# Convolution of the context columns on GpSimd, head mixes in pairs

### What is the reference?

```python
def conv_mixer(x, buf, w_in, dw_w, dw_b, ln_g, ln_b, w_out):
    a, gl, z = jnp.split(x @ w_in, 3, axis=-1)
    u_all = jnp.concatenate([buf, a * jax.nn.sigmoid(gl)], axis=1)
    c = depthwise_causal_conv(u_all, dw_w)            # width 31, one filter per channel
    c = layer_norm(c + dw_b, ln_g, ln_b)
    return (jax.nn.silu(c) * jax.nn.silu(z)) @ w_out, u_all[:, -30:]

def dilated_attn_mixer(x, kv_bufs, p0, w_in, w_out):
    # groups (window, dilation) = (128, 1), (512, 4), (2048, 16), each with own q, k, v of 16 heads
    # query t sees t, t-d, ..., t-W of its group; the three softmaxes merge by their denominators
    ...
    return (merged_heads * jax.nn.silu(z)) @ w_out, new_kv
```

### What does the change do?

The context columns leave `convolve`, `taps` and `conv_out`; GpSimd computes them from one product of 31 x 48 per partition and a tree of sums. `u_rep` becomes 374 columns wide instead of 566. Heads are mixed in pairs, channels on the partitions, so that the transposes of the output go away and the reciprocal of each softmax's sum is spread by a small matmul. There are 7 fillers instead of 20, the first attention unit takes its `y_hi` products as soon as `y_hi` is there, the last output units are split by k, and the last four cache copies wait for the last weights.

```diff
-FILL = (6, 14)
+FILL = (3, 4)
-NREP = M0 + NM + SHIFTS * (PACKS - 1)
+NREP = NM + SHIFTS * (PACKS - 1)
+CTX_STEPS = 7
-COPY1_AT = {1, 5, 9, 55, 57, 59, 61, 70, 73, 76, 77, 78, 79, 80, 81, 83}
+COPY1_AT = {1, 5, 9, 55, 57, 59, 61, 70, 73, 76, 78, 80}
-OUT_TICK = {5: 0, 9: 1, 13: 2, 17: 3}
+OUT_TICK = {2 * j + 3: j for j in range(KC)}
+GATES = ((0, 1), (2, 3), (4, 5), (6,), (7,))
...
-            copy_next(len(COPIES))
+            for left in range(3, -1, -1):
+                sp.wait_ge(hi_done, UNITS - left)
+                copy_next(1)
...
                 for m in range(PACKS):
-                    for at, size, x0, step in ((0, NM, M0, 1), (NM, NCTX, CTX0, CLASSES)):
-                        x = slice(x0 + SHIFTS * m, x0 + SHIFTS * m + (size - 1) * step + 1, step)
-                        for g in range(GROUPS):
-                            mm = pe.matmul(conv_bank(j)[g * IB:(g + 1) * IB, at:at + size], bands[:, j % 2, g, m, :],
-                                           u_rep[:, j % 2, g, x], start=m == 0 and at == 0, stop=m == PACKS - 1 and at > 0)
+                    for g in range(GROUPS):
+                        mm = pe.matmul(conv_bank(j)[g * IB:(g + 1) * IB, 0:NM], bands[:, j % 2, g, m, :],
+                                       u_rep[:, j % 2, g, SHIFTS * m:SHIFTS * m + NM], start=m == 0, stop=m == PACKS - 1)
...
+                    if r == 0:
+                        pe.wait_ge(y_hi_done, k + 1)
+                        at = slice(c * HALF, (c + 1) * HALF)
+                        for x, w in ((y_hi, w_hi), (y_hi, w_lo), (y_lo, w_hi)):
+                            if x is y_lo:
+                                pe.wait_ge(y_lo_done, k + 1)
+                            ...
...
-            def mix(h):
-                pe.wait_ge(pt_out, h + 1)
...
+            def mix(j):
+                pe.wait_ge(pt_out, 2 * j + 2)
...
                 for at, (g, col, n) in enumerate(PT_CHUNKS):
-                    v = v12[:, g - 1, cols] if g else v0[0:n, at, cols]
-                    mm = pe.matmul(o_cols(h), probsT[0:n, h % 2, at, :], v, start=at == 0, stop=at == NPT - 1)
+                    for par in range(2):
+                        h = 2 * j + par
+                        cols = slice(h * HD, (h + 1) * HD)
+                        v = v12[:, g - 1, cols] if g else v0[0:n, at, cols]
+                        mm = pe.matmul(o_cols(j)[par * HD:(par + 1) * HD, :], v, probsT[0:n, par, at, :],
+                                       start=at == 0, stop=at == NPT - 1)
...
-            project_out(6)
-            project_out(7)
+            project_out(6, (0,))
+            project_out(7, (0,))
+            project_out(6, (1,))
+            project_out(7, (1,))
...
+            def context(j):        # GpSimd
+                pool.wait_ge(u_done, 2 * j + 2)
+                if j == 0:
+                    pool.wait_ge(vec_in, 16)
+                else:
+                    pool.wait_ge(ctx_tap, CTX_STEPS * j)
+                step = lambda op: op.then_inc(ctx_tap, 1)
+                row = u_in[:, j, CTX0:NU]
+                x = bass.AP(row.tensor, row.offset, [list(row.ap[0]), [1, W], [CLASSES, NCTX]])
+                step(pool.tensor_tensor(prod[:, 0:W, :], x, vec[:, j, 0:W].unsqueeze(2).to_broadcast([P, W, NCTX]), ALU.mult))
+                pool.wait_ge(ctx_tap, CTX_STEPS * j + 1)
+                step(pool.tensor_tensor(prod[:, 0:15, :], prod[:, 0:15, :], prod[:, 16:31, :], ALU.add))
+                for i, n in enumerate((8, 4, 2, 1)):
+                    pool.wait_ge(ctx_tap, CTX_STEPS * j + 2 + i)
+                    step(pool.tensor_tensor(prod[:, 0:n, :], prod[:, 0:n, :], prod[:, n:2 * n, :], ALU.add))
+                pool.wait_ge(ctx_tap, CTX_STEPS * j + 6)
+                pool.wait_ge(xy_lo_done, j + 1)
+                step(pool.tensor_tensor(res[:, j, C_CTX:C_OWN], prod[:, 0, :], vec[:, j, V_DWB:V_DWB + 1].to_broadcast([P, NCTX]),
+                                        ALU.add))
...
             def conv_out(j):
-                dve.wait_ge(tap, 2 * (j + 1) * DVE_TAPS)
+                dve.wait_ge(tap, (j + 1) * DVE_TAPS)
+                dve.wait_ge(ctx_tap, CTX_STEPS * (j + 1))
...
-                dve.tensor_tensor(r[:, C_CTX:C_OWN], a[:, NM:NM + NCTX], c[:, NM:NM + NCTX], ALU.add)
```

More of the change, by code:

```diff
@@ L233, in build @@
             bands = sb("bands", [P, 2, GROUPS, PACKS, IB], where=lay0)
-            acc = sb("acc", [P, 2, NM + NCTX], where=lay0)
+            acc = sb("acc", [P, 2, NM], where=lay0)
             sg = sb("sg", [P, 2, NX], where=lay0)
@@ L237, in build @@
             ident_rep = sb("ident_rep_sb", [P, IB], where=lay0)
-            spare = sb("spare", [P, 256], where=lay0)
+            prod = sb("prod", [P, W + 1, NCTX], where=lay0)
+            spare = sb("spare", [P, 352], where=lay0)
             x_hi = sb("x_hi", [P, KC, NX], F32R, lay0)
@@ L278, in build @@
             mask_p = sb("mask_p_sb", [P, NS], where=lay1)
-            o_tok = sb("o_tok", [P, D], where=lay1)
+            o_part = sb("o_part", [P, KC, NOWN], where=lay1)
+            share_T = sb("share_T", [P, 2, NOWN], where=lay1)
             y_tok = sb("y_tok", [P, D], where=lay1)
@@ L329, in build @@
         tap = sem("tap")
+        ctx_tap = sem("ctx_tap")
         bands_done = sem("bands_done")
@@ L356, in build @@
         res_done = sem("res_done")
+        y_hi_done = sem("y_hi_done")
         y_done = sem("y_done")
@@ L388, in build @@
         o_out = sem("o_out")
-        ot_done = sem("ot_done")
+        weighted = sem("weighted")
         mid_done = sem("mid_done")
@@ L467, in build, with o_cols @@
         PAIRS = KC // 2
-        def o_cols(h):
-            return B[2][0:NOWN, h % 4 * HD:(h % 4 + 1) * HD]
+        def o_cols(j):
+            return B[2][:, j % 2 * NOWN:(j % 2 + 1) * NOWN]
         tick_slot = {i: r for r, i in HEAD_AT.items()}
@@ L477, in keys_taken @@
             return max(i + 1 for s, i in STRIP.items() if s[0][0] == "k" and new_slot[i] < slot)
-        def ot_bank(u):
-            return B[7]
+        SHARE_COLS = slice(NPT * NOWN, (NPT + 1) * NOWN)
         users = [(r, 0, ("y", h), yt_out, h + 1) for r, h in YTURN_AT.items()]
@@ L487, in build @@
         users += [(r, 4, ("value", t), value_out, t + 1) for r, t in VALUE_AT.items()]
-        users += [(r, 5, ("out", u), mid_done, u + 1) for r, u in OT_AT.items()]
         users.sort(key=lambda x: x[:2])
@@ L495, in _ @@
             copies = iter(COPIES)
+            assert sum(COPY_AT.values()) + len(COPY1_AT) + 4 == len(COPIES)
             def copy_next(count):
@@ L555, in load_rep @@
                 for g in range(GROUPS):
-                    row = u_in[g * IB:(g + 1) * IB, j, 0:NREP]
+                    row = u_in[g * IB:(g + 1) * IB, j, M0:M0 + NREP]
                     src = bass.AP(row.tensor, row.offset, [list(row.ap[0]), [1, SHIFTS], [1, NREP]])
@@ L851, in project @@
                     k = 2 * u + c
+                    if r == 0:
[4 more added lines that the diff above has]
+                                pe.wait_ge(y_lo_done, k + 1)
+                            for (a, size), out in zip(rows(b), outs):
+                                mm = pe.matmul(out[0:size, :], x[:, k, a:a + size], w[:, n % RING, at],
+                                               start=k == 0 and x is y_hi and w is w_hi, stop=False)
+                        continue
                     if r < 8:
@@ L988, in turn_probs @@
                                       ident[0:NOWN, 0:NOWN])
+                if h % 2:
+                    pe.wait_ge(share_done, h // 2 + 1)
+                    for par in range(2):
+                        mm = pe.matmul(B[6][par * HD:(par + 1) * HD, SHARE_COLS],
+                                       share[0:NOWN, h - 1 + par:h + par].to_broadcast([NOWN, HD]),
+                                       ident[0:NOWN, 0:NOWN], start=True, stop=True)
                 mm.then_inc(pt_done, 1)
-            def mix(h):
-                pe.wait_ge(pt_out, h + 1)
-                slot = tick_slot[h + 2]
+            def mix(j):
+                pe.wait_ge(pt_out, 2 * j + 2)
+                slot = tick_slot[2 * j + 3]
                 pe.wait_ge(ss_out, sum(x < slot for x in score_slot))
                 pe.wait_ge(new_out, keys_taken(slot))
[L997 to L1001, removed]
-                for at, (g, col, n) in enumerate(PT_CHUNKS):
-                    v = v12[:, g - 1, cols] if g else v0[0:n, at, cols]
-                    mm = pe.matmul(o_cols(h), probsT[0:n, h % 2, at, :], v, start=at == 0, stop=at == NPT - 1)
+                if j:
+                    pe.wait_ge(o_out, j)
+                if j % (KC // 2) == 0:
+                    pe.wait_ge(evac, STEP[("v2", j // 4)] + 1)
+                for at, (g, col, n) in enumerate(PT_CHUNKS):
+                    for par in range(2):
+                        h = 2 * j + par
[3 more added lines that the diff above has]
```

(94 more changed lines are left out.)

### Where does the old version spend its time?

The page is one execution under the profiler, slowest core; times in us unless marked ns, Lnnn a source line. Parts: engine busy times, 40 slices in busy tenths (PEclk is TensorE's granted clock), DMA queues, the critical chain, the costliest instruction groups (busy, mean ns, idle before and its releaser), DMA issues.

```text
span 494.2 us, 9199 instructions; the slowest of 8 cores (486.3 to 494.2 us)
## 1 busy us (share of the span) xinstructions
PE 469.5 (95%) x3647; PEld 369.4 (75%) x3647; DVE 363.1 (73%) x715; ACT 201.6 (41%) x274; POOL 2.7 (1%) x12
## 2 busy tenths in 40 slices
PE   7989999999999989999999889999999999999973
PEld 7989888988889989987776558865568766656752
DVE  2699878999887878879556886565665566667855
ACT  4752022211326664447335464353542433333451
POOL 0000000000000000001000000000000000000000
PEclk9999999999999999989999999999999999999996
DMA  8999866888876799856998999999979699989981
GB/s 196 310 347 256 244 185 197 215 275 201 286 228 168 226 240 250 246 175 191 246 251 240 263 317 291 300 321 299 297 230 279 197 268 323 307 234 268 212 197 67
DMA packets 35118, 121.60 MB, mean 246 GB/s; under 512 B 6772, under 2 KB 9460, under 8 KB 32708
## 3 DMA queue, kind: packets, MB, share of 16 engines
q1 hardware_dynamic: 35076, 121.02, 84.8%
HBM read 106.20 MB, written 27.34 MB: 270 GB/s over the span
## 4 chain that ended last, share of the span: by engine, by line
PE 69%; DMA 14%; DVE 8%; issue 3%; ACT 2%; SPq 2%; DVEq 0%; ACTq 0%
PE pair L678 35%; PE pair L686 14%; DMA landing<-w_units 10%; PE pair L702 7%; PE pair L868 3%; DVE w_lo L1285 3%; DMA tiles<-v_pieces 2%; DMA u_rep<-u_in 2%; PE pair L976 1%; ACT w_hi L1106 1%; PE pair L921 1%; PE pair L1004 1%; SPq L520 1%; DVE res L1399 1%; PE pair L939 1%
## 5 line engine op out<-in xcount | busy, mean ns | idle before, releaser
L1285 DVE TENSOR_TENSOR w_lo<-landing,w_hi 128x1024 fp32r<-128x1024 f32 (+1 forms) x122 | 145.8, 1202 | 29.7 <-ACT w_hi L1106 22.8
L1106 ACT ACTIVATE w_hi<-landing 128x1024 fp32r<-128x1024 f32 x118 | 123.8, 1055 | 103.7 <-PE pair L678 56.9
L678 PE MATMUL pair<-w_hi,y_hi 128*128 128x512 f32 (+2 forms) x176 | 73.7, 419 | 2.7 <-DVE w_lo L1285 2.7
L678 PE MATMUL pair<-w_lo,y_hi 128*128 128x512 f32 (+2 forms) x176 | 69.4, 394 | 0.0
L678 PE MATMUL pair<-w_hi,y_lo 128*128 128x512 f32 (+2 forms) x176 | 69.3, 394 | 0.0
L1349 DVE SCALAR_TENSOR_TENSOR acc<-u_in,vec_sb,acc 128x358 f32<-128x358 f32 (+1 forms) x160 | 57.4, 444 | 0.0
L686 PE MATMUL pair<-x_hi,w_hi 128*128 128x260 f32 x256 | 53.2, 289 | 2.3 <-DVE w_lo L1285 1.8
L686 PE MATMUL pair<-x_lo,w_hi 128*128 128x260 f32 x256 | 52.1, 286 | 0.0
L686 PE MATMUL pair<-x_hi,w_lo 128*128 128x260 f32 x256 | 52.0, 285 | 0.0
L678 PEld LDWEIGHTS pair<-w_hi,y_hi 128*128 128x128 f32 (+2 forms) x176 | 30.2, 171 | 22.1 <-issue 7.8
L686 PEld LDWEIGHTS pair<-x_hi,w_hi 128*128 128x128 f32 x256 | 40.0, 191 | 3.7 <-DVE w_lo L1285 2.0
(11 more groups left out here) (198 smaller groups left out, 661.4 us busy)
## 6 DMA issues: line engine op xcount, KB each, us to landing
landing<-w_units SPq DMA_DIRECT2D x118, 512.0 KB, 7.3
kept<-cache SPq DMA_DIRECT2D x36, 480.0 KB, 7.2
u_rep<-u_in SPq DMA_DIRECT2D x32, 283.0 KB, 6.1
tiles<-k_pieces SPq DMA_DIRECT2D x6, 1024.0 KB, 10.4
tiles<-v_pieces SPq DMA_DIRECT2D x6, 1024.0 KB, 9.1
kept<-cache SPq DMA_DIRECT2D x8, 504.0 KB, 16.4
u_in<-xu SPq DMA_DIRECT2D x8, 290.0 KB, 8.7
res<-xy SPq DMA_DIRECT2D x1, 1536.0 KB, 13.0
```

The lines of the kernel that those rows point to most:

```text
L678: mm = pe.matmul(out, *ops, start=first and q == 0, stop=last and q == 2)
L1106: act.activation(w_hi[:, n % RING, :], land(n), ACT.Copy).then_inc(hi_done, 1)
L1285: return dve.tensor_tensor(out, x, hi_.bitcast(F32), ALU.subtract)
```

### How fast was the old version?

| | |
|---|---|
| median of 3 runs | 496.17 us (493.85 to 496.44) |
| the profiled execution | 495.94 us, span of its slowest core 494.2 us |
| spans of the 8 cores | 486.3 to 494.2 us |
| PE / PEld / DVE busy | 469.5 (95%) / 369.4 (75%) / 363.1 us (73%) |
| ACT / POOL busy | 201.6 (41%) / 2.7 us (1%) |
| DMA | 121.60 MB, mean 246 GB/s, 85% of 16 engines |
| chain that ended last | PE 69%, DMA 14%, DVE 8%, issue 3% |

### What was expected?

The prediction took TensorE to set the pace where the change acts first, in the convolution stage. Its terms summed to 496.2 - 8 - 2.5 - 1.5 - 3 = 481 us, 8 in 10 between 473 and 490.

### What happened to the run time?

Slower: a run takes 4.2% more time than it did.

The changed kernel is slower: 4.2% by the ratio of its times to those of before, 1.0416, with a 95% interval of 1.0311 to 1.0522. Its best time of six is 513.28 us; the kernel before took 493.85 to 496.44 us in four executions of six and 506.47 and 509.96 us in the other two.

A forecast was written before the change was run, and what follows sets the result against it.

The forecast's parts named there:

- TensorE sets the pace of the stage and gains 1.0 us for a chunk from losing the 48-column matmuls: Convolution stage: TensorE's 4.03 us of matmuls per chunk shrink by 1.0 us, chosen between 0.5 and 2.0; 8 us in all.
- VectorE loses eleven 48-column taps at 290 ns, 3.3 us for a chunk, and is gone as a second limit: Convolution stage: VectorE sheds about 3.3 us of each 15.7 us period, which removes it as second limit.
- GpSimd needs 6 to 11 us for a chunk: Convolution stage: 2,976 columns per chunk on GpSimd, at two to four times its memsets' price per column, cost 6 to 11 us.
- That lies inside the period, and so costs nothing: Convolution stage: GpSimd's 6 to 11 us fit the new 14.7 us period, the result being needed only one chunk later.
- The rival to slower, "or holds VectorE up as long; then about 510 us": Convolution stage: GpSimd needs 18 us per chunk or holds VectorE that long; kernel ends at about 510 us; slower 0.07.
- Head mixes in pairs save 2.5 us: Attention heads: mixing two heads side by side, without transposes of the output, should save 2.5 us.
- Fewer fillers and the early start on y_hi save 1.5 us: Filler matmuls and first unit: thirteen fewer fillers and a first unit that begins on y_hi save 1.5 us.
- Moving four cache copies behind the last weights gives 3 us back: Kernel end: the last weights take 19.74 us to land beside cache copies; four copies less there give 3 us back.

### Why was the prediction wrong?

The main cause of the outcome is that GpSimd's sums and products, which read SBUF, hold up VectorE's taps in SBUF: the ten that take two tensors from it (the running sum and the input), and the first, which takes one. The two engines take turns where they were thought to run side by side. With GpSimd's 9.7 us for a chunk put beside VectorE's eleven taps, the taps took 12.0 us instead of 6.7; VectorE, until then second behind TensorE, set the pace. In the middle of the stage a chunk came every 19.4 us, where it had come every 15.7 us; from the first chunk's taps to the last's the mean period was 17.9 us instead of 15.3, 18.1 us in seven periods, and the convolution stage was over at 171.2 us instead of 152.8. (Core times here are medians over cores with a mean granted clock above 0.965.)

Point by point:

- **TensorE sets the pace of the stage and gains 1.0 us for a chunk from losing the 48-column matmuls.** Right while GpSimd is kept out. Without GpSimd's work the convolution's matmuls took 3.15 us instead of 4.03, 0.88 us less for each chunk, and the stage was over at 143.1 us, 9.7 us earlier. The term of 1.0 us was a choice between 0.5 and 2.0, and so its nearness to 0.88 is partly luck. In the changed kernel none of it showed, because TensorE waited: it was busy for 37 of 45 us.
- **VectorE loses eleven 48-column taps at 290 ns, 3.3 us for a chunk, and is gone as a second limit.** Wrong in size. In the kernel before, all 22 tap instructions of a chunk took 7.8 us from the first start to the last end:

```profile
101.36 0.70 DVE L1346 TENSOR_SCALAR acc<-u_in,vec_sb 128x358 f32<-128x358 f32 x2
101.97 7.18 DVE L1349 SCALAR_TENSOR_TENSOR acc<-u_in,vec_sb,acc 128x358 f32<-128x358 f32 x20
```

The eleven that are left, with GpSimd out of the way, take 6.7 us. So the removal is worth 1.1 us. (Eleven times 290 ns is also 3.2 us and not 3.3.) Taps that depend on one another come 0.63 us apart, and the 48-column taps had sat mostly in that gap. The mean of 290 ns was the length of an instruction, not what it adds.
- **GpSimd needs 6 to 11 us for a chunk.** Right: 4.30 + 1.73 + 3.16 + 0.53 us, 9.7 us.
- **That lies inside the period, and so costs nothing.** This is the step that failed. It priced GpSimd as an engine beside the others and looked at who waits for its result. Nobody did. The cost was that VectorE was held: 3.1 us in the first tap (3.54 against 0.46) and 2.2 us in the ten others (8.41 against 6.24), 5.3 us in each chunk (rounded from 5.25). With no slack to speak of (VectorE was busy for 42.23 of 45 us before), 5.3 us more and 1.1 us less made the period VectorE's. The Trainium skill states the rule in SBUF — State Buffer, Who interferes with whom: GpSimd's port pair is also VectorE's second one, an exclusive lock for the whole instruction, and a VectorE instruction with two inputs in SBUF contends with a GpSimd instruction that reads SBUF, not with one that only writes. The runs agree. With memsets of 6.8 us a chunk in place of GpSimd's sums and products the ten taps took 6.24 us; with the same instructions on tiles that VectorE does not touch the taps were held all the same (2.84 and 8.49 us; core time 500.9 us against 478.6 with GpSimd's work left out); with GpSimd started after the taps the hold moved to the construction of the bands (3.54 us for 0.81), while a sum with one input in PSUM kept its length. What the runs do not part is reading from the kind of instruction: memsets were the only GpSimd instructions tried that do not read.
- **The rival to slower, "or holds VectorE up as long; then about 510 us".** Its second half is what came about; slower as a whole had been given a chance of 0.07. The numbers agree better than the working behind them: the stage did run at 17.9 us a chunk in the mean and the cores ended at 508.6 us, but GpSimd took 3.3 ns a column and not 6, and the hold was 5.3 us a chunk and not 18. That was enough, because VectorE was already busy for 42.23 of 45 us. So 510 is right in kind and lucky in size.
- **Head mixes in pairs save 2.5 us.** About right. From the first head's scores to the last's it took 119.8 us before, 117.5 us in the kernel with only the context columns put back (core medians, on different chips), and 118.6 us in the changed kernel itself: 1.2 to 2.3 us.
- **Fewer fillers and the early start on y_hi save 1.5 us.** Not seen: from the second LayerNorm's sums to the first transpose behind it took 20.5 us before and 20.9 us with the context columns put back.
- **Moving four cache copies behind the last weights gives 3 us back.** Not seen at the end: from the last head's scores to the end of the core it took 21.4 us before and 21.6 us with the context columns put back. The long landing did leave the chain, but VectorE's part of the last heads and then the same last matmuls took its place:

```profile
472.56 0.46 DVE w_lo L1310
473.02 0.09 issue
473.13 0.49 issue
473.62 0.19 DVE mid_lo L1310
473.81 0.32 issue
474.13 5.03 PE pair L685 x21
```

These are lines of the chain of that kernel, core 5, where the kernel before waited for weights until 480 us. A landing of 19.74 us in a chain is not 19.74 us to be had: what stands close behind it decides. All other parts of the change together were worth 1.1 us on cores that kept their clock (486.5 against 487.6 us on one chip), where 7 were forecast. By the slowest core even these are not shown: with only the context columns put back the whole kernel had a median of 505.94 us against 493.19 before, with some cores at a lower granted clock in each of its nine executions, and why is open.

Also lost in the changed kernel: TensorE, which waits there, has a granted clock of 0.92 instead of 1.00 in the stretch from 95 to 140 us (core 2). VectorE sets the end of the stage, so it should cost little within it. Between the end of the stage and the second LayerNorm, cores of the changed kernel took 60.6 us, against 57.9 before, with a mean granted clock of 0.94 to 0.97 in that stretch, against 1.00 on all eight cores before. With GpSimd's work left out three cores took 57.9 us there at 1.00, and a fourth 59.4 us at 0.97. So the clock accounts for this part as far as the cores show; no run changed it alone.

### What carries over to other kernels?

Before work goes to an idle GpSimd, list what VectorE runs meanwhile. Where its instructions take two tensors from SBUF and GpSimd's read SBUF, price GpSimd's time as time of VectorE instead of laying the two side by side, wherever GpSimd is put in the period. The full sum is an upper bound: 9.7 us of GpSimd's instructions made the taps 5.3 us longer, and, with GpSimd started after them, the instructions behind the taps 5.6 us. GpSimd memsets overlapped with taps of two tensors, and a VectorE sum with an input in PSUM overlapped with GpSimd's product; the first tap, a `tensor_scalar`, was held by both the memsets and the products. And price the removal of small instructions by how far apart the others then start, not by their own length.

### What did the runs show of the hardware?

- Held time is counted as busy time and has no releaser, so the waits are silent. The sign is an instruction far longer than others of its shape: 3.54 us for 0.46 in the first tap. Among the other taps of the changed kernel, all of one shape, the shortest took 0.59 us and the longest 1.98.
- The hold works in both directions. GpSimd's product began 0.16 us after a `w_lo` subtraction of VectorE (two tensors from SBUF, 1.21 us) and took 4.30 us; where it began beside sums with an input in PSUM it took 3.45 us.
- After each GpSimd instruction one VectorE instruction got through: the first four taps took 3.54, 1.95, 1.2 and 0.8 us beside GpSimd instructions of 4.30, 1.73, 1.16 and 0.76 us. In the 10 us from GpSimd's first start to its last end VectorE still did some 4.6 us of its usual work, an estimate from the lengths that the same instructions have without GpSimd.
- A `tensor_scalar` with one tensor input is held too, and by memsets as well. With memsets in the place of the products it took 0.55 us instead of 0.46, and in all eight chunks it ended 0.20 us after the memset beside which it began, as it ended 0.20 to 0.22 us after the product in the changed kernel. The Trainium skill, in SBUF — State Buffer, Who interferes with whom, counts `tensor_scalar` among the instructions that can take both port pairs when their operands allow it, and these contend with GpSimd.
